# Experts of an encoder block: the down projection multiplies fp32 weights as they were transferred, instead of split ones

**Trace summary.** The page is one execution under the profiler, slowest core; times in us unless marked ns, Lnnn a source line. Parts: engine busy times, 40 slices in busy tenths (PEclk is TensorE's granted clock), DMA queues, the critical chain, the costliest instruction groups (busy, mean ns, idle before and its releaser), DMA issues. The chain is left out here.

```text
span 2404.6 us, 27378 instructions
## 1 busy us (share of the span) xinstructions
PE 2020.5 (84%) x9746; PEld 1557.4 (65%) x9746; DVE 1312.7 (55%) x1382; ACT 969.9 (40%) x1251; POOL 592.9 (25%) x326
## 2 busy tenths in 40 slices
PE   4968688686798999989799979989379999999992
PEld 3746477473587887777577768745257776666661
DVE  2779789696721122227522231111368888888884
ACT  3223223131141132236444342101057777777771
POOL 4267373754743342212000002200200000000002
PEclk7988888787699999999855569999689999999996
DMA  3312321322331231211383011131579999999997
GB/s 107 102 39 79 83 70 52 92 66 79 96 98 51 79 87 53 61 44 44 87 248 107 1 36 53 52 107 62 218 258 379 381 382 380 377 368 378 374 339 258
DMA packets 233408, 374.37 MB, mean 156 GB/s; under 512 B 10176, under 2 KB 189760, under 8 KB 208640
## 3 DMA queue, kind: packets, MB, share of 16 engines
q1 hardware_dynamic: 229456, 358.99, 44.2%
q0 software_dynamic: 3456, 12.58, 1.4%
q10 hardware_dynamic: 432, 1.96, 0.2%
HBM read 315.89 MB, written 56.03 MB: 155 GB/s over the span
## 5 line engine op out<-in xcount | busy, mean ns | idle before, releaser
L1914 DVE TENSOR_TENSOR e_w_low<-e_raw,e_w_high 128x2048 fp32r<-128x2048 f32 x192 | 434.9, 2288 | 110.2 <-ACT e_w_high L1910 110.2
L1910 ACT ACTIVATE e_w_high<-e_raw 128x2048 fp32r<-128x2048 f32 x192 | 363.0, 1916 | 107.1 <-PEq L1641 33.4
L168 PE MATMUL bank<-h_high,w_w_high 128*128 128x256 f32 x960 | 341.5, 356 | 33.1 <-issue 7.6
L168 PE MATMUL bank<-h_low,w_w_high 128*128 128x256 f32 x960 | 332.0, 346 | 0.0
L168 PE MATMUL bank<-h_high,w_w_low 128*128 128x256 f32 x960 | 330.8, 345 | 0.0
L460 POOL TENSOR_TENSOR w_w_low<-w_raw,w_w_high 128x1024 fp32r<-128x1024 f32 x76 | 192.2, 2530 | 476.4 <-ACT w_w_high L455 476.4
L168 PEld LDWEIGHTS bank<-h_high,w_w_high 128*128 128x128 f32 x960 | 192.0, 200 | 62.1 <-issue 38.4
L1926 PE MATMUL bank<-e_w_high,e_xT_high 128*96 128x512 f32 x512 | 206.2, 403 | 8.2 <-DVE e_xT_low L2004 6.7
L805 DVE SCALAR_TENSOR_TENSOR ssd_xc<-ssd_conv_in,ssd_conv_p,ssd_xc 128x774 f32<-128x774 f32 x144 | 202.4, 1405 | 10.8
L168 PEld LDWEIGHTS bank<-h_low,w_w_high 128*128 128x128 f32 x960 | 191.9, 200 | 18.9 <-issue 2.4
L168 PEld LDWEIGHTS bank<-h_high,w_w_low 128*128 128x128 f32 x960 | 191.1, 199 | 19.2
(11 more groups left out here) (264 smaller groups left out, 3851.3 us busy)
## 6 DMA issues: line engine op xcount, KB each, us to landing
e_raw<-in_w_gate SPq DMA_DIRECT2D x64, 1024.0 KB, 14.1
e_raw<-in_w_up SPq DMA_DIRECT2D x64, 1024.0 KB, 14.4
e_raw<-in_w_down SPq DMA_DIRECT2D x64, 1024.0 KB, 14.3
w_raw<-in_w_in SPq DMA_DIRECT2D x60, 512.0 KB, 4.6
ssd_decays<-decay_sums SPq DMA_DIRECT2D x48, 512.0 KB, 5.7
rows_in<-zeros SPq DMA_DIRECT2D x4, 4512.0 KB, 45.0
e_x<-rows_in SPq DMA_DIRECT2D x32, 384.0 KB, 15.1
rows_out<-e_y SPq DMA_DIRECT2D x32, 384.0 KB, 14.7
```

Source lines behind the costliest of these rows:

```text
L168: last = pe.matmul(out, lhs[k][a], rhs[k][b], start=(k == 0 and m == 0), stop=(k == n - 1 and m == 2))
L1910: act.activation(pair[n].high[:, :], core.raw[c][:, :], ACT.Copy).then_inc(high_ok, 1)
L1914: dve.tensor_tensor(pair[n].low[:, :], core.raw[c][:, :], pair[n].high[:, :].bitcast(F32), ALU.subtract).then_inc(low_ok, 1)
```

**Starting point.**

- time, median of 3 runs: 2406.8 us (2391.88 to 2423.22)
- profiled execution, its own time: 2406.45 us
- its span: 2404.6 us
- TensorE busy in the span: 2020.5 us (84%)
- VectorE busy: 1312.7 us (55%)
- ScalarE busy: 969.9 us (40%)
- mean traffic of the DMA: 156 GB/s

**Reference program.**

```python
def hier_moe(h, w_router_group, b_router_group, w_router_expert, b_router_expert, w_gate, w_up, w_down):
    ...
    rows = h_pad[row_tok].reshape(n_blocks, ROW_BLOCK, d)

    def expert_block(args):
        xb, e = args
        return (jax.nn.silu(xb @ w_gate[e]) * (xb @ w_up[e])) @ w_down[e]

    out = lax.map(expert_block, (rows, block_e)).reshape(n_rows, d)
    y = jnp.zeros((t + 1, d), jnp.float32).at[row_tok].add(out.astype(jnp.float32) * row_w[:, None])
    return y[:t].reshape(b, s, d).astype(h.dtype)

def encoder_layer(x, ...):
    ...
    x = x + merged @ w_o
    x = x + hier_moe(rmsnorm(x, norm_ffn), w_router_group, b_router_group, w_router_expert,
                     b_router_expert, w_gate, w_up, w_down)
    return x
```

**Modification.** The down projection multiplies the fp32 chunk in its transfer buffer with fp32 hidden rows, one product where there were three. ScalarE's roundings and VectorE's subtractions of the down chunks, and the low part of the transposed hidden rows, are gone. The four pair buffers now belong to the four gate and up chunks, one each. A down chunk's transfer buffer is loaded anew once TensorE has multiplied it (`down_used`), and its load is issued after the two gate loads of expert e+2, no longer before them.

```diff
@@ -1888,12 +1880,12 @@
         xT = [Pair(sb, f"e_xT{u}", [P, KD, CAP]) for u in range(2)]
         silu = [sb(f"e_silu{u}", [CAP, DE]) for u in range(2)]
         hidden = [sb(f"e_hidden{u}", [CAP, DE]) for u in range(2)]
-        hT = [Pair(sb, f"e_hT{u}", [P, KE, CAP]) for u in range(2)]
+        hT = [sb(f"e_hT{u}", [P, KE, CAP]) for u in range(2)]
         y = [sb(f"e_y{u}", [CAP, D]) for u in range(2)]
         x_in, y_out = ([sem(f"{name}{u}") for u in range(2)] for name in ("e_x_in", "e_y_out"))
-        high_ok, low_ok, used = sem("e_high_ok"), sem("e_low_ok"), sem("e_used")
-        x_tr, xh_ok, xl_ok, silu_ok, hidden_ok, h_tr, hh_ok, hl_ok, y_ok = (
-            sem(f"e_{n}") for n in ("x_tr", "xh_ok", "xl_ok", "silu_ok", "hidden_ok", "h_tr", "hh_ok", "hl_ok", "y_ok"))
...
@@ -1903,28 +1895,33 @@
             sp.wait_ge(low_ok, position + 1)
             load_chunk(sp, core, e, c)
 
-        def round_chunk(act, n, at, c, turn):
-            act.wait_ge(core.raw_in[c], 16 * turn + 16)
-            if at is not None:
-                act.wait_ge(used, at - PAIRS + 1)
-            act.activation(pair[n].high[:, :], core.raw[c][:, :], ACT.Copy).then_inc(high_ok, 1)
-
-        def lower_chunk(dve, n, at, c):
-            dve.wait_ge(high_ok, at + 1)
-            dve.tensor_tensor(pair[n].low[:, :], core.raw[c][:, :], pair[n].high[:, :].bitcast(F32),
+        def load_down(sp, e, c):
+
+            sp.wait_ge(down_used, 2 * e + c - 1)
+            load_chunk(sp, core, e, 4 + c)
+
+        def round_chunk(act, e, c, opens=False):
+            act.wait_ge(core.raw_in[c], 16 * e + 16)
+            if not opens:
+                act.wait_ge(used, gate_up(e, c) - PAIRS + 1)
+            act.activation(pair[c].high[:, :], core.raw[c][:, :], ACT.Copy).then_inc(high_ok, 1)
+
+        def lower_chunk(dve, e, c):
+            dve.wait_ge(high_ok, gate_up(e, c) + 1)
+            dve.tensor_tensor(pair[c].low[:, :], core.raw[c][:, :], pair[c].high[:, :].bitcast(F32),
                               ALU.subtract).then_inc(low_ok, 1)
 
-        def multiply(pe, n, at, lhs, k0, ks, outs, first, last):
-
-            pe.wait_ge(low_ok, at + 1)
-            width = len(outs) * 512
-            for k in range(ks):
-                for j, out in enumerate(outs):
-                    cols = slice(k * width + j * 512, k * width + (j + 1) * 512)
-                    for m, (a, b) in enumerate(((lhs.high, pair[n].high), (lhs.high, pair[n].low),
-                                                (lhs.low, pair[n].high))):
-                        done = pe.matmul(out, a[:, k0 + k, :], b[:, cols], start=(first and k == 0 and m == 0),
-                                         stop=(last and k == ks - 1 and m == 2))
+        def multiply(pe, e, c, lhs, out):
+
+            pe.wait_ge(low_ok, gate_up(e, c) + 1)
+            half = c % 2
+            for k in range(KD // 2):
+                cols = slice(k * DE, (k + 1) * DE)
+                for m, (a, b) in enumerate(((lhs.high, pair[c].high), (lhs.high, pair[c].low),
+                                            (lhs.low, pair[c].high))):
+                    done = pe.matmul(out, a[:, KD // 2 * half + k, :], b[:, cols],
+                                     start=(half == 0 and k == 0 and m == 0),
+                                     stop=(half == 1 and k == KD // 2 - 1 and m == 2))
             done.then_inc(used, 1)
 
         def pe_turn_rows(pe, e, u, i):
@@ -1936,31 +1933,34 @@
             last.then_inc(x_tr, 1)
 
         def pe_expert(pe, e, u, i, first=False, last=False):
-            at = 0 if first else gate_up(e, 0)
-            n = [slot(1 if first else u, c) for c in range(6)]
             gate, up = core.bank[GATE + u][0:CAP, :], core.bank[UP][0:CAP, :]
             pe.wait_ge(xl_ok, 2 * e + 2)
             for c in range(2):
-                multiply(pe, n[c], at + c, xT[u], 4 * c, 4, [gate], c == 0, c == 1)
+                multiply(pe, e, c, xT[u], gate)
             if not last:
                 pe_turn_rows(pe, e + 1, 1 - u, i + u)
-            for c in range(2):
-                multiply(pe, n[2 + c], at + 2 + c, xT[u], 4 * c, 4, [up], c == 0, c == 1)
+            for c in range(2, 4):
+                multiply(pe, e, c, xT[u], up)
             if not first:
-                pe_down(pe, e - 1, 1 - u, [n[4], n[5]])
+                pe_down(pe, e - 1, 1 - u)
             pe.wait_ge(hidden_ok, e + 1)
             for k in range(KE):
                 done = pe.transpose(core.bank[ACT_T][:, k * CAP:(k + 1) * CAP], hidden[u][:, bass.ds(k, P, KE)],
                                     core.ident[0:CAP, 0:CAP])
             done.then_inc(h_tr, 1)
 
-        def pe_down(pe, e, u, n, last=False):
-            pe.wait_ge(hl_ok, e + 1)
+        def pe_down(pe, e, u):
+            pe.wait_ge(h_ok, e + 1)
             if not (isinstance(e, int) and e == 0):
                 pe.wait_ge(y_ok, e)
-            outs = [core.bank[OUT + j][0:CAP, :] for j in range(2)]
             for c in range(2):
-                multiply(pe, n[c], down(e, c, last), hT[u], 2 * c, 2, outs, c == 0, c == 1)
+                pe.wait_ge(core.raw_in[4 + c], 16 * e + 16)
+                for k in range(KE // 2):
+                    for j in range(2):
+                        done = pe.matmul(core.bank[OUT + j][0:CAP, :], hT[u][:, KE // 2 * c + k, :],
+                                         core.raw[4 + c][:, k * D + j * 512:k * D + (j + 1) * 512],
+                                         start=(c == 0 and k == 0), stop=(c == 1 and k == KE // 2 - 1))
+                done.then_inc(down_used, 1)
 
         def act_rows(act, e, u):
...
@@ -1969,33 +1969,28 @@
                                core.bank[TURN + j][:, 0:4 * CAP].rearrange("p (k r) -> p k r", k=4),
                                ACT.Copy).then_inc(xh_ok, 1)
 
-        def act_out(act, e, u, i, last=False):
-            act.wait_ge(used, down(e, 1, last) + 1)
+        def act_out(act, e, u, i):
+            act.wait_ge(down_used, 2 * e + 2)
             act.wait_ge(y_out[u], 16 * i)
             for j in range(2):
                 last = act.activation(y[u][:, j * 512:(j + 1) * 512], core.bank[OUT + j][0:CAP, :], ACT.Copy)
             last.then_inc(y_ok, 1)
 
         def act_expert(act, e, u, i, first=False, last=False):
-            at = 0 if first else gate_up(e, 0)
-            act.wait_ge(used, at + 2)
+            act.wait_ge(used, gate_up(e, 2))
             act.activation(silu[u][:, :], core.bank[GATE + u][0:CAP, :], ACT.Silu).then_inc(silu_ok, 1)
             if not last:
                 act_rows(act, e + 1, 1 - u)
-            if not first:
                 for c in range(2):
-                    round_chunk(act, slot(u, 4 + c), down(e - 1, c), 4 + c, e - 1)
-            if not last:
-                for c in range(2):
-                    round_chunk(act, slot(1 - u, c), gate_up(e + 1, c), c, e + 1)
+                    round_chunk(act, e + 1, c)
             if not first:
                 act_out(act, e - 1, 1 - u, i - (1 - u))
             act.wait_ge(h_tr, e + 1)
-            act.activation(hT[u].high[:, :, :], core.bank[ACT_T][:, 0:KE * CAP].rearrange("p (k r) -> p k r", k=KE),
-                           ACT.Copy).then_inc(hh_ok, 1)
+            act.activation(hT[u][:, :, :], core.bank[ACT_T][:, 0:KE * CAP].rearrange("p (k r) -> p k r", k=KE),
+                           ACT.Copy).then_inc(h_ok, 1)
             if not last:
                 for c in range(2, 4):
-                    round_chunk(act, slot(1 - u, c), gate_up(e + 1, c), c, e + 1)
+                    round_chunk(act, e + 1, c)
 
         def dve_rows(dve, e, u):
             for j in range(2):
@@ -2005,25 +2000,17 @@
                                   core.bank[TURN + j][:, 0:4 * CAP].rearrange("p (k r) -> p k r", k=4),
                                   xT[u].high[:, k, :].bitcast(F32), ALU.subtract).then_inc(xl_ok, 1)
 
-        def dve_expert(dve, e, u, first=False, last=False):
-            at = 0 if first else gate_up(e, 0)
+        def dve_expert(dve, e, u, last=False):
             if not last:
                 dve_rows(dve, e + 1, 1 - u)
-            if not first:
                 for c in range(2):
-                    lower_chunk(dve, slot(u, 4 + c), down(e - 1, c), 4 + c)
+                    lower_chunk(dve, e + 1, c)
             dve.wait_ge(silu_ok, e + 1)
-            dve.wait_ge(used, at + 4)
+            dve.wait_ge(used, gate_up(e, 4))
             dve.tensor_tensor(hidden[u][:, :], silu[u][:, :], core.bank[UP][0:CAP, :], ALU.mult).then_inc(hidden_ok, 1)
             if not last:
-                for c in range(2):
-                    lower_chunk(dve, slot(1 - u, c), gate_up(e + 1, c), c)
-            dve.wait_ge(hh_ok, e + 1)
-            dve.tensor_tensor(hT[u].low[:, :, :], core.bank[ACT_T][:, 0:KE * CAP].rearrange("p (k r) -> p k r", k=KE),
-                              hT[u].high[:, :, :].bitcast(F32), ALU.subtract).then_inc(hl_ok, 1)
```

(35 more changed lines are left out.)

**Outcome.** Change in run time: +0.93%.

| | before | after |
|---|---|---|
| time, median of 30 runs each | 2400.97 us | 2412.36 us |
| lowest and highest | 2370.13, 2423.22 us | 2407.68, 2429.28 us |
| span of the profiled execution | 2404.6 us | 2428.7 us |

The ratio is 1.0093 (95% interval 1.007 to 1.0116): a little slower, by less than 2%. The medians alone lie 11.4 us (0.5%) apart, the means of all 30 executions 15.2 us (2401.0 and 2416.2 us, 0.6%). Every ratio here leaves out executions that are over 1.5% longer than the fastest of their own kernel, here the ten slowest of before and none of after, so it puts the change a little too high.

The account below looks back on a forecast made before the run. The prediction took TensorE to bound the expert stage, with DMA a close second limit. From 2406.8 us it added 45 for longer fp32 products, minus 7 of returned idle and 3 at the end: 2442 us, range 2418 to 2466.

Parts of the forecast that it names:

- The size of TensorE's loss: Down projection on TensorE: eight fp32 products take 7.0 us instead of 5.6, 1.4 us more per expert, +45 us over 32 experts.
- The term given back: Expert stage: with DMA's bytes spread over a longer period, part of TensorE's 0.4 us idle per expert returns, -7 us.
- a sign against DMA setting the pace: Expert stage: busy TensorE speaks against DMA alone setting 18.0 us per expert; faster by over 2% got chance 0.03.
- 3 back at the end: Last expert: its down product no longer waits for a rounding and a subtraction, -3 us.
- down chunks reloaded later: Down chunks held until multiplied: 1 us stall per expert would give about 2470 us; slower by over 2% got chance 0.23.
- the removed roundings and subtractions were off the path: Two of six roundings (1.92 us each) and subtractions (2.29 us) per expert go; VectorE is busy only 82 to 84%.

**Why the prediction was right, and where it was not.**

**Main cause.** The kernel became 0.9% slower by the ratio (1.0093, interval 1.007 to 1.0116; medians 2400.97 and 2412.36 us, means of 30 executions 15.2 us apart) because TensorE's part of the down projection grew from 5.55 to 6.87 us per expert, 1.32 us, and TensorE now sets the pace of all experts: 19.30 us each. It did not become 42 us slower (32 times 1.32) because the kernel before was already held at 19.02 us per expert by its transfers in 19 of its 31 intervals from one expert to the next, where the longer product costs only 0.28 us. Cutting 7% of the bytes brought the kernel before to 17.98 us per expert throughout (ratio 0.9913) and left the changed one at 19.31 us (its ratio to the kernel before was 1.0114). With half of the fp32 products left out of the changed kernel, and all bytes kept, it ran at 15.9 us per expert only until expert 3, and at 18.96 us on average from expert 4 on.

**The size of TensorE's loss was right.** It was forecast as 7.0 minus 5.6 us per expert, 45 us in all, from fp32 products of an earlier stage in the trace of before; measured are 1.32 us and 42 us. The forecast rested on seeing that the profile logs an fp32 product as two records: that stage had 192 records for 96 products, and the changed kernel has 16 for the 8 products of an expert. Two records of 0.429 us, at a granted clock of 1.00 (2.4 GHz), are 0.86 us for 512 columns, 3.7 times the 0.231 us of one fp32r product. The Trainium skill, "FP8 and Floating Point Precision", section "TensorE Precision Notes", says that true FP32 takes four passes through the array; the trace comes near to that.

**The term given back was too small.** The prediction took 18.0 us as the time per expert of the whole stage and TensorE's idle as 0.4 us of it, of which it put 7 us as coming back (0.4 us times 32 would be 12.8). The stretch it divided, 2005.09 to 2329.07 us, holds 17 experts and not 18: 19.06 us each. Against the 17.98 us that TensorE needs, 19 intervals had 1.04 us each to give back, 19.8 us. The step that failed is the count, and the reading behind it: busy shares of 99.3 and 96.5% looked like no more than 0.4 us of idle per expert, and like a sign against DMA setting the pace, which it did in those 19 intervals. Most of the first of the two stretches lies ahead of 1973 us, where the slower pace begins. From there to 2334.68 us TensorE was busy 96.7% of the time, so 11.9 us of idle are logged where 19.8 us were lost. Part of the difference is overlap: a matmul record of 0.39 us overlaps the next, which starts after 0.23, so a wait has to be longer than the overlap before it counts as idle. In one case the next start came 1.19 us after the last product's instead of 0.24, and 0.80 us were logged as idle. The rest was not taken apart. The spacing of one recurring instruction shows the whole loss, the busy share doesn't.

**The time.** Forecast were 45 from TensorE, 7 back from its idle and 3 back at the end, +35 us in all. Between the two traces the expert stage gives 42.2 from TensorE, 19.8 back from the transfers' floor, 0.8 back around the first expert and 5.2 back at the last: +16.4 us, beside 15.2 us between the means. At the last expert, 5.31 us of waiting for a subtraction became 1.32 and 0.27 us of waiting for chunks. Around the first, a wait of 1.57 us for a subtraction is gone, and in its place TensorE waits 2.33 us instead of 0.84 for the product of silu and up, which now stands behind two subtractions in VectorE's queue; the rest is the granted clock, with 11 products at 0.43 us from start to start in the trace of after and 15 in that of before, and 14 in two other traces with the changed kernel's products.

The direction was right, and so was the mechanism, a longer product on the engine that sets the pace; the size was over twice the measured one. That the range 2418 to 2466 us held owes something to luck: the ratio applied to the 2406.8 us that the prediction started from (a median of three executions, 6 us above that of 30) gives 2429 us, inside; the plain median after, 2412.4 us, lies below its lower end.

**The other ways the time could have gone.** It was held possible that down chunks reloaded later, only after TensorE has multiplied them, stall TensorE. That did not come true in the changed kernel: a down chunk lands 8.2 us after its issue, with 15.9 us from the release to the next use (19.30 less half of 6.87). It is a real danger: when ScalarE and VectorE still had to read those chunks for nobody, in the same in-order queues as their urgent work, the kernel took some 87 and 123 us more than before (ratios 1.0382 and 1.0527). That the removed roundings and subtractions were off the path was right: with as much work put back on tiles that were ready, the ratio was 1.0076 and the time per expert 19.31 us.

**What to carry to other kernels.**

Where TensorE and the transfers are close, measure each limit by itself, by the distance in time of one recurring instruction over the whole stage and not by a busy share or one stretch: a lead in the buffers can hide the slower limit for a dozen rounds. A longer time on one engine costs only what it rises above the other limit, here 0.28 of 1.32 us once the lead is used up. Moving a reader of a transfer buffer to a slower or later engine moves the reload too, so every in-order queue that reads that buffer has to be looked at with it.

**What the runs showed of the hardware.**

- The DMA share was 0.99 to 1.02 in the four kernels with the full bytes that kept to 19 us per expert, whether the transfers set the pace (373 to 375 GB/s; a down chunk of 1 MB landed after 14.5 us in the kernel before, and after 16.5 us with half of the products left out of the changed one) or not (366 to 367 GB/s, 8.2 us in the changed kernel). The landing time told the two apart, the share didn't. The Trainium skill, "DMA: Bandwidth & Descriptors", section "Bandwidth", gives 425 GB/s for a 16 MB load by a core alone; this mix of loads and a store in 1 MB and 384 KB pieces stayed at 373 to 375 in two kernels that were waiting for it.
- Three fp32r products of 512 columns took 0.69 us (24 in 5.55), one fp32 product 0.86 us (8 in 6.87), so the three products of a split take TensorE 0.81 of the time of one fp32 product: 0.231 us from one fp32r start to the next, 0.429 us from one fp32 record to the next, with two records to a product.
- A small load waits as long as the large ones around it in the same queue: the 384 KB of rows took 15.3 us to land from 2060 to 2340 us of the kernel before, the 1 MB chunks 14.3 to 14.6 us, and in the changed kernel 8.7 us beside 7.1 to 8.2 us.
